# State updates of the samples on 32 shared rows instead of two strips of 16 rows

**Profile.** How to read it: one execution, slowest core, us unless ns; L and a number is a source line. 1 busy time by engine, 2 the same in 40 slices (tenths; PEclk the granted TensorE clock), 3 DMA queues, 4 the chain that set the end, 5 groups by cost and what they waited for, 6 DMA issues and landing times.

```text
span 1966.1 us, 39310 instructions
## 1 busy us (share of the span) xinstructions
PE 1901.9 (97%) x16534; PEld 1826.0 (93%) x16534; DVE 1239.7 (63%) x2182; ACT 919.1 (47%) x1343; POOL 422.7 (22%) x713
## 2 busy tenths in 40 slices
PE   6999998999999999999999999999999999999996
PEld 5999998999999999999999999999999999999996
DVE  8654558677666666665778777776655555544544
ACT  5533444454454545445556666654333333433442
POOL 6678678688300000000000000000000000000000
PEclk9999999999999999999999999999999999999998
DMA  6776755455544544545454444445554454555542
GB/s 264 279 268 233 270 205 180 152 183 167 198 154 131 194 171 144 189 142 193 140 163 163 154 150 161 153 163 183 185 193 165 160 186 137 196 173 169 172 165 88
DMA packets 91520, 350.63 MB, mean 178 GB/s; under 512 B 11760, under 2 KB 12160, under 8 KB 87760
## 3 DMA queue, kind: packets, MB, share of 16 engines
q1 hardware_dynamic: 76896, 280.53, 42.8%
q0 software_dynamic: 11568, 47.50, 6.8%
q10 hardware_dynamic: 2880, 20.09, 2.7%
HBM read 321.15 MB, written 26.92 MB: 177 GB/s over the span
## 4 chain that ended last, share of the span: by engine, by line
PE 63%; DVE 4%; ACT 3%; issue 2%; DMA 0%; POOL 0%; ACTq 0%; DVEq 0%
PE ps L1647 62%; DVE w_lo L1061 2%; ACT g_t L586 1%; ACT L586 1%; ACT w_hi L586 1%; DVE g_X L1061 1%; PE ps L1964 0%; DVE acc L1058 0%; DVE g_b L1504 0%; DVE acc L1055 0%; DMA a_h<-in_a_h 0%; PE ps L1818 0%; DMA out_hg_p<-h_Sp 0%; DVE g_k L1061 0%; ACT g_k L586 0%
## 5 line engine op out<-in xcount | busy, mean ns | idle before, releaser
L1647 PE MATMUL ps<-h_hi,w_hi 128*128 128x288 f32 x2960 | 890.3, 301 | 26.3 <-DVE w_lo L1061 9.5
L1061 DVE TENSOR_TENSOR w_lo<-raw,w_hi 128x1024 fp32r<-128x1024 f32 x522 | 653.2, 1264 | 394.2 <-ACT w_hi L586 391.0
L1647 PE MATMUL ps<-h_hi,w_lo 128*128 128x288 f32 x2960 | 876.3, 296 | 0.0
L1647 PE MATMUL ps<-h_lo,w_hi 128*128 128x288 f32 x2960 | 871.3, 295 | 3.6 <-DVE h_lo L1061 3.6
L586 ACT ACTIVATE w_hi<-raw 128x1024 fp32r<-128x1024 f32 x522 | 547.7, 1056 | 513.9 <-PE ps L1647 498.2
L1647 PEld LDWEIGHTS ps<-h_hi,w_hi 128*128 128x128 f32 x2960 | 557.7, 188 | 49.0 <-issue 29.8
L1647 PEld LDWEIGHTS ps<-h_lo,w_hi 128*128 128x128 f32 x2960 | 559.0, 189 | 4.2 <-DVE h_lo L1061 4.2
L1647 PEld LDWEIGHTS ps<-h_hi,w_lo 128*128 128x128 f32 x2960 | 558.9, 189 | 0.7
L1647 PE MATMUL ps<-br_hi,w_hi 128*128 128x288 f32 x640 | 192.5, 301 | 1.6 <-DVE d_gate L1067 1.6
L1647 PE MATMUL ps<-br_hi,w_lo 128*128 128x288 f32 x640 | 188.8, 295 | 0.0
L1647 PE MATMUL ps<-br_lo,w_hi 128*128 128x288 f32 x640 | 188.2, 294 | 0.0
(11 more groups left out here) (386 smaller groups left out, 2306.2 us busy)
## 6 DMA issues: line engine op xcount, KB each, us to landing
raw<-in_w SPq DMA_DIRECT2D x522, 512.0 KB, 3.8
w_scratch<-st_wide POOLq DMA_DIRECT2D x72, 128.0 KB, 3.5
a_w<-w_scratch POOLq DMA_DIRECT2D x8, 1152.0 KB, 8.1
acc<-in_kc ACTq DMA_DIRECT2D x4, 2048.0 KB, 7.8
vc<-in_vc ACTq DMA_DIRECT2D x4, 2048.0 KB, 9.5
c_S<-in_gla POOLq DMA_DIRECT2D x4, 1024.0 KB, 6.2
out_gla_s<-c_S POOLq DMA_DIRECT2D x4, 1024.0 KB, 5.0
h_S<-in_hgrn POOLq DMA_DIRECT2D x8, 512.0 KB, 3.9
```

The source lines that it names most:

```text
L1061: return dve.tensor_tensor(out, a, b, ALU.subtract)
L1647: return pe.matmul(out, a, b, start=start, stop=stop)
```

**Old kernel.**

| | before |
|---|---|
| time, median of 3 | 1968.23 us |
| profiled execution | 1967.86 us, span 1966.1 us |
| TensorE matmul (PE) | 1901.9 us busy, 97% |
| VectorE (DVE) | 1239.7 us busy, 63% |
| ScalarE (ACT) | 919.1 us busy, 47% |
| GpSimd (POOL) | 422.7 us busy, 22% |
| granted TensorE clock | 0.993 of full speed |

**Computes.**

```python
def step(S, inp):
    qi, ki, vi, gi = inp
    b = jnp.cumsum(gi, axis=2)
    inter = jnp.einsum("nhtk,nhkv->nhtv", qi * jnp.exp(b), S)
    ...
    att = jnp.einsum("nhtk,nhsk,nhtsk->nhts", qi, ki, decay)
    intra = jnp.einsum("nhts,nhsv->nhtv", att, vi)
    b_last = b[:, :, -1]
    S_new = jnp.exp(b_last)[..., None] * S + jnp.einsum(
        "nhsk,nhsv->nhkv", ki * jnp.exp(b_last[:, :, None] - b), vi)
    return S_new, inter + intra
```

**Change tried.** The second copy on partitions 64 to 79 goes away for the values and for the keys: its matmuls and its ScalarE copies. The mask `in_seq` covers 32 rows and 8 samples; one VectorE instruction writes 32 x 1024 where two wrote 16 x 512. `g_vm` takes all of `g_prod`, `of_states` moves to the tile that holds `rstd` and `sd`, and `own` to other columns. The two matmuls of an update now both read rows 0 to 31 of `g_kT` and 512 of the 1024 columns each. The small matmuls of the pairs and of the queries on the states stay.

```diff
@@ tiles
+        in_seq = sb("in_seq", [TS, NB])
-        rstd = sb("rstd", [P, T])
-        sd = sb("sd", [P, T])
+        norm = sb("norm", [P, 2, T])
+        rstd, sd = norm[:, 0], norm[:, 1]
-        g_vm = g_prod[:].rearrange("p l t -> p (l t)")[:, 0:512]
+        g_vm = g_prod[0:TS].rearrange("p l t -> p (l t)")
-            return g_prod[:].rearrange("p l t -> p (l t)")[:, 512:512 + 2 * nv * P].rearrange("p (h c) -> p h c", h=2)
-        halves_of_samples = (slice(0, 16), slice(64, 80))
+            return norm[:].rearrange("p a t -> p (a t)")[:, 0:2 * nv * P].rearrange("p (h c) -> p h c", h=2)
+        up = ps[:, 5:7].rearrange("p a c -> p (a c)")
@@ ScalarE, split_values and turned_keys
                 f(vals[2][0:TS, 2], ps[0:TS, 4, 0:nv * P], ACT.Copy, "g_vT")
-                f(vals[2][64:80, 2], ps[64:80, 4, 0:nv * P], ACT.Copy, "g_vT")
                 f(g_kT[0:TS, 2], ps[0:TS, 5, 2 * P:3 * P], ACT.Copy, "g_kT")
-                f(g_kT[64:80, 2], ps[64:80, 5, 2 * P:3 * P], ACT.Copy, "g_kT")
@@ VectorE, attention
-                own = flat[0:TS, 0:96].rearrange("p (l t) -> p l t", t=TS)
+                own = flat[0:TS, 448:544].rearrange("p (l t) -> p l t", t=TS)
@@ VectorE, own_values
-                n = 4 // nv
+                n = NB // nv
...
-                for rows in halves_of_samples:
-                    ins = mul(g_vm[rows].rearrange("p (b v) -> p b v", v=nv * P),
-                              vals[2][rows, 2].unsqueeze(1).to_broadcast([16, n, nv * P]),
-                              in_strip[rows, half * n:(half + 1) * n].unsqueeze(2).to_broadcast([16, n, nv * P]))
-                sg(ins, "g_vm")
+                sg(mul(g_vm.rearrange("p (b v) -> p b v", v=nv * P),
+                       vals[2][0:TS, 2].unsqueeze(1).to_broadcast([TS, n, nv * P]),
+                       in_seq[:, half * n:(half + 1) * n].unsqueeze(2).to_broadcast([TS, n, nv * P])), "g_vm")
@@ VectorE, new_states
-                for j in range(2):
-                    for b in range(n):
-                        of = 4 * j + half * n + b
-                        s = vals[0][:, of]
-                        ins = stt(s, s, g_eb[:, of:of + 1], ps[:, 5 + j, b * nv * P:(b + 1) * nv * P], ALU.mult, ALU.add)
+                for b in range(n):
+                    s = vals[0][:, half * n + b]
+                    ins = stt(s, s, g_eb[:, half * n + b:half * n + b + 1], up[:, b * nv * P:(b + 1) * nv * P],
+                              ALU.mult, ALU.add)
@@ TensorE, turn_values
-                    pe.transpose(ps[0:TS, 4, v * P:(v + 1) * P], vals[1][:, v, SEQ:T], ident[:])
-                for v in range(nv):
-                    ins = mm(ps[64:80, 4, v * P:(v + 1) * P], vals[1][:, v, SEQ + 16:T], ident[:])
+                    ins = pe.transpose(ps[0:TS, 4, v * P:(v + 1) * P], vals[1][:, v, SEQ:T], ident[:])
@@ TensorE, all_pairs
-                pe.transpose(ps[0:TS, 5, 2 * P:3 * P], g_X[:, FINAL, SEQ:T], ident[:])
-                sg(mm(ps[64:80, 5, 2 * P:3 * P], g_X[:, FINAL, SEQ + 16:T], ident[:]), "g_kt")
+                sg(pe.transpose(ps[0:TS, 5, 2 * P:3 * P], g_X[:, FINAL, SEQ:T], ident[:]), "g_kt")
@@ TensorE, updates
-                for j, rows in enumerate(halves_of_samples):
-                    ins = mm(ps[:, 5 + j], g_kT[rows, 2], g_vm[rows])
-                sg(ins, "g_up")
+                mm(ps[:, 5], g_kT[0:TS, 2], g_vm[:, 0:512])
+                sg(mm(ps[:, 6], g_kT[0:TS, 2], g_vm[:, 512:1024]), "g_up")
```

More of the change, by code:

```diff
@@ L233, in build @@
         g_lb = sb("g_lb", [P, 4, WT], F32, g_st)
-        g_vm = g_prod[:].rearrange("p l t -> p (l t)")[:, 0:512]
+        g_vm = g_prod[0:TS].rearrange("p l t -> p (l t)")
+        g_own = sb("g_own", [P, NB, 32], F32, g_st)
         def of_states(nv):
-            return g_prod[:].rearrange("p l t -> p (l t)")[:, 512:512 + 2 * nv * P].rearrange("p (h c) -> p h c", h=2)
-        halves_of_samples = (slice(0, 16), slice(64, 80))
-        g_own = sb("g_own", [P, NB, 32], F32, g_st)
+            return norm[:].rearrange("p a t -> p (a t)")[:, 0:2 * nv * P].rearrange("p (h c) -> p h c", h=2)
         v_st = ExitStack()
@@ L277, in build @@
         strips = levels[:, 1250:1254]
-        in_strip = levels[:, 1254:1258]
-        in_strip2 = levels[:, 1258:1262]
         a_B = levels[:, 0:1024].rearrange("p (n k s) -> p n k s", n=4, k=2)
@@ L383, in _ @@
                                     fill=1.0, base=0, pattern=[[-1, P]], channel_multiplier=1))
-            for mask, width, pattern, first in ((in_group[:], 16, [[-16, 8]], 0), (in_half[:, 0], 64, [[-64, 2]], 0),
-                                                (in_strip, NT, [[-NT, 4]], 0), (in_strip2, NT, [[-NT, 4]], 64)):
+            for mask, width, pattern in ((in_group[:], 16, [[-16, 8]]), (in_half[:, 0], 64, [[-64, 2]]),
+                                         (in_seq[:], NT, [[-NT, NB]])):
                 link(pool.memset(mask, 1.0))
-                for base, sign in ((-first, 1), (first + width - 1, -1)):
+                for base, sign in ((0, 1), (width - 1, -1)):
                     link(pool.affine_select(out=mask, in_=mask, compare_op=ALU.is_ge, fill=0.0, base=base,
@@ L393, in _ @@
                 link(tt(ALU.add, near, near, by_strip[:, :, n]))
-            link(tt(ALU.add, in_strip, in_strip, in_strip2))
             link(tt(ALU.add, strips, in_group[:, 0:8:2], in_group[:, 1:8:2]))
@@ L1381, in own_values @@
                 else:
-                    w("vT", 4, 4)
-                for rows in halves_of_samples:
-                    ins = mul(g_vm[rows].rearrange("p (b v) -> p b v", v=nv * P),
-                              vals[2][rows, 2].unsqueeze(1).to_broadcast([16, n, nv * P]),
-                              in_strip[rows, half * n:(half + 1) * n].unsqueeze(2).to_broadcast([16, n, nv * P]))
-                sg(ins, "g_vm")
+                    w("vT", 3, 3)
+                sg(mul(g_vm.rearrange("p (b v) -> p b v", v=nv * P),
+                       vals[2][0:TS, 2].unsqueeze(1).to_broadcast([TS, n, nv * P]),
+                       in_seq[:, half * n:(half + 1) * n].unsqueeze(2).to_broadcast([TS, n, nv * P])), "g_vm")
             def new_states(i, nv, vals, half):
                 w, wv = heads_of(i, nv)
-                n = 4 // nv
+                n = NB // nv
                 wv("up", half + 1)
@@ L1874, in mixed @@
                 sg(ins, "g_o")
-                w("kT", 3, 3)
+                w("kT", 2, 2)
                 mm(ps[:, 4, 0:nv * P], g_kT[:, 0], vals[2][:, 0], True, False)
```

**Outcome.** Change in run time: -0.33%.

The kernel after takes 1961.35 us against 1968.08 us before (medians of 10 runs each), a ratio of 0.9967 with a 95% interval from 0.9958 to 0.9977: by that ratio 6.5 us less, between 4.5 and 8.3. Run once more beside the kernel before (experiment 5) it came to 0.9961 (0.9949 to 0.9974).

The account below looks back on a forecast made before the run. The prediction took PE to set the pace in the stretches of the twelve heads. It summed 1968.2 + 0.8 (GLA heads) - 4.8 (HGRN heads) to about 1964.3 us, with a range of 1961.0 to 1968.8.

Parts of the forecast that it names:

- four terms of the heads: GLA heads: removed matmuls minus 3 x 0.3 us, updates plus 2 x 0.55; HGRN heads: longer update hidden, removed matmuls minus 0.6.
- Updates dearer on shared rows: Update matmuls in the heads: their pieces can no longer overlap on shared rows, plus 0.55 us per pair.
- The removed copies: 28 small fp32 matmuls for values and keys in the twelve heads go away, 0.3 us saved each.
- GLA heads: PE nearly never idle there: minus 3 x 0.3, plus 2 x 0.55, so plus 0.2 us per head, 0.8 in all.
- HGRN heads: the update hidden: The longer update pair goes into PE's idle time beside the ScalarE chain, some 1.3 us per head.
- HGRN heads: the values' copy: Removed matmuls, values' included, stand after the idle time where PE is the limit: minus 0.6 us per head, 4.8 in all.
- VectorE and ScalarE: nothing: VectorE saves an instruction's start per masking, ScalarE 24 small copies; both have idle time, so no gain.

Follow-up runs that it names:

- experiment 5: The kernel after the change run once more, unchanged, beside the kernel before: 1958.80 us against 1966.90, ratio 0.9961 (0.9949 to 0.9974).

**Why the prediction held its direction and range, and where its steps missed.**

The time forecast was 1964.3 us with a range from 1961.0 to 1968.8, most likely within 0.3% of before. Measured were 1961.35 us and 0.33% less (0.23 to 0.42%). It fell inside the range, at its fast edge, and the gain was 6.5 us instead of 3.9. The measured 0.33% lies just beyond the band of 0.3% that was given a chance of 0.76, though its interval reaches into it. The sum named four terms of the heads and came to 4.0 us less for them (plus 0.8 and minus 4.8); the traces show 2.8 to 3.0 us less. That the total is right in direction and range is owed in part to terms that were off in opposite directions.

**The main cause.** The gain has two parts. In the heads TensorE no longer makes the second copies of keys and values, while the dearer updates count only in the GLA heads; from the first head to behind the last this is worth 2.8 us in the traces before and after (2.6 us ahead, then 5.4), and 2.95 us in the trace of the changed kernel with the tiles in their old places, whose time was 0.9977 of the kernel before (0.9966 to 0.9987). The other part has nothing to do with the work removed: the new mask tile moves the later tiles by 32 bytes per partition, and the 768 matmuls on the memory tokens, which read the tiles m_hi and m_lo, then follow every 116.7 to 116.9 ns instead of 120.0, which is 2.4 to 2.5 us. An unused tile of that size in the kernel before gave the same step and a ratio of 0.9984 (0.9973 to 0.9995) by itself.

**Updates dearer on shared rows: right, mis-sized.** The prediction took 0.55 us more for each pair of update matmuls; it is 0.86 (2.38 us between neighbours instead of 1.52). It compared "1.7 us or a little more", the bare columns of four pieces in turn, with the measured 1.25 us of the old pair. But these 1.25 hold some 0.4 us of going in and out besides the columns of two turns, and that stays. On shared rows there are two more turns of 0.43 us, as the columns give it, so 1.25 + 0.86 = 2.11 us, and measured are 2.38 - 0.27 = 2.11. The Trainium skill, TensorE: Matmul & The Clock Gate, "Why this matters for your kernels", states that matmuls with few rows of contraction run concurrently on distinct row groups and that one with 32 rows takes as long as one with 128. The traces agree with the first: on two strips two pieces take 0.70 us together, where one alone takes 0.69, and on shared rows they come in turn. No run here shows the second.

**The removed copies: mis-sized for the keys.** The prediction took 0.3 us for each removed matmul, from its start to the next. In the two traces the keys' copy is worth 0.52 us per head, since a gap of 0.20 us in front of it (592.01 to 592.21) goes too: after, the next projection starts 0.03 us behind the transpose (588.62 to 588.65). Put back alone this copy cost 6.13 us over 12 heads in the trace. The two copies of a GLA head's values cost 0.37 us each, 0.74 together, when they were put back alone.

**GLA heads.** The forecast was plus 0.2 us per head. It is minus 0.74 (values), minus 0.52 (keys), plus 2 x 0.86 (updates) = plus 0.46, and the traces show plus 1.77 for the four. Right in sign, and twice the size.

**HGRN heads: the update hidden, right.** The dearer update was to go into the idle time of TensorE (PE) while the chain of ScalarE and VectorE runs, and it did: from the sum of squares of one head to the small matmuls of the next head's pairs it is 30.18 us before and 30.15 after, and PE's waits for w_lo fell from 9.5 to 4.0 us. With both copies put back, so that in the heads little but the updates and their masks differs from before, the kernel lost 6.7 us in all heads, which the 8 update pairs of the GLA heads explain with 6.9.

**HGRN heads: the values' copy, wrong.** The prediction held that the removed matmuls stand behind the idle time, where PE is the limit, and counted 0.6 us per head. The values' one doesn't: the same chain goes on to g_X, PE now waits 0.50 us for it ahead of the small matmuls of the pairs in seven heads, and put back alone this copy cost nothing in those. In the first HGRN head PE waits only 0.14 us there, and the copy cost 0.2. So beside that the keys alone count, 0.52 us each. That the total came near is luck: the two errors, keys too small and values counted, nearly cancel, forecast 4.8 us for the eight heads, measured 4.5.

**VectorE and ScalarE: nothing, in line with the traces.** Both have their idle time; no part of the gain had to be put down to their shorter work. Their part was not tried alone.

**What was left out.** That a tile of 32 bytes per partition changes the pace of matmuls elsewhere was not in the sum. This is the 2.4 to 2.5 us that took the time towards the edge of the range: with the tiles in their old places the changed kernel took 1963.36 us, near the forecast.

**What stays open.** 2.8 to 3.0 us of the heads and 2.5 of the tiles are some 5.4 of the 6.5; the rest is within the interval. GpSimd's shorter set-up is not needed for it: with its four steps taken out of the kernel before alone, the ratio was 0.9995 (0.9986 to 1.0005), which still leaves room for 2.8 us. In the ten profiles of this study TensorE reached the first head anywhere from 574.9 to 584.5 us; most of this spread, up to 8.4 us, arises between 296 us and the first head, where nothing was changed, and its cause was not looked for. Why the place of a tile changes the step of the matmuls was not tried. Of the tiles that the 768 matmuls read only m_hi and m_lo moved. The matmuls of 288 columns on br_hi and br_lo, whose tiles moved too, kept 133.2 to 133.3 ns. And a step can differ without any move: those on o_hi and o_lo, near the end, followed every 134.4 ns in three traces with the new places, the first one of the kernel after among them, and every 133.3 in the other seven, the second one of the same kernel among them. Over 768 of them that is 0.8 us, and it is where the kernel after loses from 5.9 to 5.2 us.

**What to carry to other kernels.**

Ask of every removed piece of work whether the stretch it stands in is paced by the engine or by a chain beside it: measure from one fixed event to the next (here sum of squares to pairs, 30.18 and 30.15 us), as a removed matmul in such a stretch only turns into a wait. Matmuls of few rows are cheap in pairs on separate strips, so weigh the copies that make this possible against what the pair costs on shared rows: here 0.86 us per pair, against 0.52 us per head for the keys and 0.37 per 128 columns of values, and the update's side is free where a chain hides it. When a result differs from the sum, look also in the stretches that the change doesn't touch, and put a spare tile of the same size into the old kernel before crediting the work removed; and look at more than one trace of a kernel, as a step can differ between two of them.

**What the runs showed of the hardware that was not expected.**

- Matmuls of 256 columns on m_hi and m_lo follow each other every 120.0 ns or every 116.7 ns, depending on a shift of 32 bytes per partition in the place of their tiles. This held in all ten profiles: 119.9 to 120.0 ns in the three kernels with the old places, 116.7 to 116.9 in the seven with the new ones. The matmuls of 288 columns on h_hi and h_lo, whose tiles stand ahead of the new one and did not move, kept 133.2 to 133.3 ns, and so did those on br_hi and br_lo, whose tiles moved.
- A small fp32 matmul of two pieces, put between a transpose and a projection, costs 0.52 us there, though its columns account for 0.21: the gap in front of it and the later start of the next one count as well.
- The four pieces of an update cost 1.25 us on two strips of 16 rows and 2.11 us on 32 shared rows. On the strips they run two at a time (0.70 us for two, 0.69 for one); on shared rows they start 0.53, 0.43 and 0.43 us apart.
- In one execution, with both second copies put back, the granted clock was 0.50, the lower of the two levels (1.2 GHz), from about 1362 to 1369 us, though the profile shows no wait of PE there; in the other nine profiles it was 1.00 over this stretch. Just ahead of it PE had gone from the projections to the small matmuls at a head's end. The matmuls of 288 columns then followed every 0.240 us instead of 0.133, and 2.3 us were lost.
